# The sample group's compression pages copied in order in DRAM and read in 16 transfers

## The diff under test

At the start of the launch's work the 256 pages that the samples' compression reads are copied in DRAM, in the order of their use, into a scratch tensor `cmp_pages` of 16 half samples x 128 partitions x 16 KB. GpSimd copies the first 128 pages in a program beside the projection (from the moment the normed rows are there, four pages to a pace mark); SyncE copies the other 128 at the end of its program in the prompt's attention, after it has started the load of the first gate weights, and waits there for the copies of both. Each copy moves one page as 128 pieces of 1 KB. Each half sample is then read with one transfer of 2 MB, 16 KB for each partition, without page numbers. The first-layer weights of the compression (1 MB) come from an input laid out on the host as the tile holds them, in one transfer in place of four.

```diff
@@ -43,6 +43,9 @@
 Q_B, KV_C, KV_S, KV_W, G_N, Q_M, IN_W = 1092, 1604, 1860, 2116, 2372, 2396, 2908
 
 S_QA, S_QB, S_QM, S_KA, S_KS, S_KW, S_KI, S_QI, N_SLOT = 0, 4, 8, 12, 14, 16, 18, 19, 21
+
+
+HALF_PAGES, PAGE_GROUP = DB * NPAGE // 2, 4
 
 
 def bucket_bounds():
@@ -550,6 +553,12 @@
             sp.dma_start(k.gate_bh[:], k.s["gates"].rearrange("b (h c) -> (b h) c", c=3)).then_inc(k.gates_in, 16)
             sp.dma_start(k.o["win_kv_s"][:, 0:WIN - 1], k.i["cache_win_kv"][:, 1:WIN]).then_inc(k.stores("old_rows"), 16)
         sp.dma_start(k.first_w, k.block_of("w_gate", 0)).then_inc(k.first_w_in, 16)
+        ids = k.kc_t[0:1, 0, :HALF_PAGES].bitcast(I32)
+        k.page_ids(sp, "sp", ids, HALF_PAGES)
+        sp.wait_ge(k.page_ids_in["sp"], 16)
+        k.copy_pages(sp, "sp", ids, HALF_PAGES, HALF_PAGES, 2 * HALF_PAGES)
+        for name in ("pool", "sp"):
+            sp.wait_ge(k.pages_out[name], 16 * HALF_PAGES)
         sp.wait_ge(k.gates_in, 16)
         sp.wait_ge(k.stores("old_rows"), 16)
 
@@ -1119,6 +1128,8 @@
         with self.ctx:
             self.store_sems = {n: nc.alloc_semaphore(name=f"stored_{n}") for n in ("new_rows", "old_rows", "mem_rows", "y_even", "y_odd", "y_sample")}
             self.first_w_in, self.gates_out, self.gates_in = (nc.alloc_semaphore(name=n) for n in ("first_w_in", "gates_out", "gates_in"))
+            self.page_ids_in = {n: nc.alloc_semaphore(name=f"page_ids_in_{n}") for n in ("pool", "sp")}
+            self.pages_out = {n: nc.alloc_semaphore(name=f"pages_out_{n}") for n in ("pool", "sp")}
             self.constants()
             xT = self.sb("xn_t", [P, KD, NCOL])
             self.xT = xT
@@ -1223,6 +1234,18 @@
         self.beside = None
         return first, tables, rows
 
+    def page_ids(self, eng, name, table, first):
+
+        eng.dma_start(table, bass.AP(self.i["page_table"].tensor, first, [[0, 1], [1, HALF_PAGES]])).then_inc(self.page_ids_in[name], 16)
+
+    def copy_pages(self, eng, name, table, first, lo, hi):
+
+        for e in range(lo, hi):
+            page = eng.value_load(table[0:1, e - first:e - first + 1], min_val=0, max_val=NPOOL - 1)
+            n, k = e // (NPAGE // 2), e % (NPAGE // 2)
+            eng.dma_start(self.s["cmp_pages"][n, :, 2 * PAGE * k:2 * PAGE * k + 2 * PAGE],
+                         self.i["cache_cmp_kv"][bass.ds(page, 1)].rearrange("a p w -> (a p) w")).then_inc(self.pages_out[name], 16)
+
     def project(self, ctx, first):
         pr = self.pr = self.sb("proj", [P, NT, IN_W], F32, ctx)
         self.project_heads(pr)
@@ -1289,6 +1312,18 @@
                 @block.sync
                 def _(sp):
                     load(sp, 0)
+            self.beside.next_step = 20
+            with self.block(40, apart=True) as block:
+                @block.gpsimd
+                def _(pool):
+                    ids = self.qs_t[0:1].rearrange("p a b -> p (a b)").bitcast(I32)
+                    pool.wait_ge(self.mixed_in, 2 * NT)
+                    self.page_ids(pool, "pool", ids, 0)
+                    pool.wait_ge(self.page_ids_in["pool"], 16)
+                    for m in range(0, HALF_PAGES, PAGE_GROUP):
+                        yield m / HALF_PAGES
+                        self.copy_pages(pool, "pool", ids, 0, m, m + PAGE_GROUP)
+
             self.beside.next_step = 5
             with self.block(62) as block:
                 @block.sync
@@ -1729,8 +1764,7 @@
     def sample_compress_weights(self, ctx, wts):
         i = self.i
         w2 = self.sb("cs_w2", [P, P], F32, ctx)
-        table = self.sb("cs_table", [1, DB * NPAGE], I32, ctx)
-        weights_in, table_in, zeroed = (self.gather_sem(f"cs_{n}") for n in ("weights_in", "table_in", "zeroed"))
+        weights_in, zeroed = (self.gather_sem(f"cs_{n}") for n in ("weights_in", "zeroed"))
         with self.block() as block:
             @block.vector
             def _(dve):
@@ -1738,21 +1772,17 @@
 
             @block.sync
             def _(sp):
-                sp.dma_start(table[:], bass.AP(i["page_table"].tensor, 0, [[0, 1], [1, DB * NPAGE]])).then_inc(table_in, 16)
-                for c in range(2):
-                    for j in range(2):
-                        src = bass.AP(i["w_cmp1"].tensor, (2 * c + j) * STRIDE * DH * HID, [[HID, P], [2 * DH * HID, STRIDE // 2], [1, HID]])
-                        sp.dma_start(wts[:, c, :, HID * j:HID * j + HID], src).then_inc(weights_in, 16)
+                sp.dma_start(wts.rearrange("p c r n -> p (c r n)"), i["w_cmp_pairs"]).then_inc(weights_in, 16)
                 sp.wait_ge(zeroed, 1)
                 for c in range(2):
                     half = slice(DH * c, DH * c + DH)
                     sp.dma_start(w2[half, half], i["w_cmp2"][c]).then_inc(weights_in, 16)
-        return w2, table, weights_in, table_in
+        return w2, weights_in
 
     def compress_samples(self, tmp, wts, weights, part):
 
         nc, i, ident = self.nc, self.i, self.ident
-        w2, table, weights_in, table_in = weights
+        w2, weights_in = weights
         tag = "cs"
         kc_t, vc, peh = self.kc_t, self.vc, self.cmp_peh
         NBUF, HALF = 3, NCH_S // 2
@@ -1782,16 +1812,11 @@
             with self.block(COMPRESS) as block:
                 @block.sync
                 def _(sp):
-                    sp.wait_ge(table_in, 16)
                     for n in range(2 * DB):
                         if n >= NBUF:
                             yield at((n - NBUF) // 2, 0.1 + 0.5 * ((n - NBUF) % 2))
                             sp.wait_ge(part_mm, n - NBUF + 1)
-                        for k in range(NPAGE // 2):
-                            e = NPAGE // 2 * n + k
-                            page = sp.value_load(table[0:1, e:e + 1], min_val=0, max_val=NPOOL - 1)
-                            sp.dma_start(ch[:, n % NBUF, k].rearrange("p c r g n -> p (c r g n)"),
-                                         i["cache_cmp_kv"][bass.ds(page, 1)].rearrange("a p w -> (a p) w")).then_inc(page_in[n % NBUF], 16)
+                        sp.dma_start(ch[:, n % NBUF].rearrange("p k c r g n -> p (k c r g n)"), self.s["cmp_pages"][n]).then_inc(page_in[n % NBUF], 16)
 
                 def keep(eng, copy, done, parity):
                     def run(u, h):
@@ -1809,8 +1834,8 @@
                 def _(pe):
                     def first(n):
                         if n == 0:
-                            pe.wait_ge(weights_in, 96)
-                        pe.wait_ge(page_in[n % NBUF], 16 * (NPAGE // 2) * (n // NBUF + 1))
+                            pe.wait_ge(weights_in, 48)
+                        pe.wait_ge(page_in[n % NBUF], 16 * (n // NBUF + 1))
                         if n >= 2:
                             pe.wait_ge((part_act, part_dve)[n % 2], n // 2)
                         for c in range(2):
@@ -4208,7 +4233,7 @@
 _FLAT = {"cache_a_kv": 3, "cache_win_kv": 3}
 _SCRATCH = [("gate8", (6, DB, 512)), ("bias_back", (16, 640)), ("bias_pos", (PAST + P, 16)), ("gates", (DB, 24)), ("score", (DB, PAST)),
             ("self_logit", (3, DB, HQ)), ("bias_head", (16, PAST)), ("cand", (P, TOPA_S)), ("bar", (DB,)), ("w8", (DB, IH)),
-            ("h", (SEQ, D))]
+            ("h", (SEQ, D)), ("cmp_pages", (2 * DB, P, 2 * PAGE * NPAGE // 2))]
 
 
 def kernel(**inputs):
@@ -4242,6 +4267,9 @@
             a = _np.ascontiguousarray(a).reshape(6, P, 4 * 512)
         if name in ("w_out", "w_pq"):
             a = _np.ascontiguousarray(a.reshape(KD, P, 2, 512).transpose(2, 1, 0, 3)).reshape(2, P, KD * 512)
+        if name == "w_cmp1":
+            pairs = a.reshape(2, 2, STRIDE // 2, 2, DH, HID).transpose(3, 4, 0, 2, 1, 5)
+            put("w_cmp_pairs", _np.ascontiguousarray(pairs).reshape(P, -1))
         if name == "cmp_pe":
             a = _np.ascontiguousarray(a.transpose(0, 2, 1))
         if name == "sub_keys":
```

## The program it belongs to

```python
n_ch = L // 16                       # strided blocks, length 32, stride 16
cmp_all = concat([cache_cmp_kv[page_table].reshape(8, 4096, 2, 2, 64), kv_cmp])   # 8 x 32 pages
ch = cmp_all.reshape(8, n_ch, 16, 2, 2, 64)
h = sum(einsum('bnrgcd,crdh->bngch', ch, w_cmp1[:, j])[:, j:j + n_cmp] for j in range(2))
kv_c = norm_k(einsum('bngch,chd->bngcd', gelu(h + pe_h), w_cmp2))
...
y = einsum('nhk,nhkd->nd', g * gelu(einsum('nhkd,nd->nhk', u_tab[e], x)), v_tab[e])  # experts
```

## Where the time went without the edit

| | |
|---|---|
| median of 3 runs | 2380.23 us (2372.84 to 2398.56) |
| the profiled execution's own time | 2387.47 us |
| its span | 2385.8 us |
| TensorE busy / weight loads | 1768.8 us (74%) / 975.5 us (41%) |
| VectorE, ScalarE, GpSimd busy | 1732.4, 702.2, 841.8 us |
| HBM read, written | 713.17 MB, 11.61 MB |
| GpSimd's queue of DMAs | 577.16 MB, 60.1% of 16 engines' span |
| SyncE's queue of DMAs | 139.44 MB, 16.0% |

### Its profile

One profiled execution on the slowest core, in us unless ns is written; L12 is line 12 of the kernel. 1 busy time (PEld: TensorE's weight loads), 2 busy tenths in 40 slices (PEclk: granted clock), 3 DMA queues, 4 the chain that ended last, 5 costly groups with the idle time before them and its releaser, 6 DMA issues. The chain is left out here.

```text
span 2385.8 us, 25204 instructions
## 1 busy us (share of the span) xinstructions
PE 1768.8 (74%) x6715; PEld 975.5 (41%) x6715; DVE 1732.4 (73%) x3933; ACT 702.2 (29%) x2087; POOL 841.8 (35%) x833
## 2 busy tenths in 40 slices
PE   7989998988799888966775956687564354965355
PEld 3367566653344344322224933454332223551021
DVE  2553677521579988999998899777568885786975
ACT  2011356630144534333432212233222131321222
POOL 1000143310033333444545532263327775332451
PEclk9999979999899999988996577798776575557777
DMA  5132330046199999899999999999989899899987
GB/s 153 50 103 71 103 134 2 2 189 270 40 401 419 418 422 414 330 404 353 404 421 372 418 357 383 342 345 379 351 312 403 329 400 417 347 349 425 420 354 308
DMA packets 167945, 722.40 MB, mean 303 GB/s; under 512 B 36074, under 2 KB 79667, under 8 KB 95803
## 3 DMA queue, kind: packets, MB, share of 16 engines
q0 software_dynamic: 84384, 577.16, 60.1%
q1 hardware_dynamic: 81698, 139.44, 16.0%
q10 hardware_dynamic: 1720, 4.19, 0.5%
HBM read 713.17 MB, written 11.61 MB: 304 GB/s over the span
## 5 line engine op out<-in xcount | busy, mean ns | idle before, releaser
L3973 ACT ACTIVATE ex_coef<-ex_dots 128x1 f32<-128x1 f32 x512 | 103.9, 203 | 991.9 <-DVE ex_dots L3950 941.5
L3916 POOL DMA_INDIRECT ex_pairs<-in_uv_tab,e_idx x147 | 192.5, 1309 | 407.4 <-issue 169.8
L3916 POOL DMA_INDIRECT branch_rows_t<-in_uv_tab,e_idx x159 | 180.3, 1134 | 250.1 <-DVE heads_t L3945 144.4
L3916 POOL DMA_INDIRECT heads_t<-in_uv_tab,e_idx x146 | 175.2, 1200 | 237.4 <-DVE heads_t L3945 135.7
L3950 DVE CUSTOM_DVE_ANT_0 branch_rows_t<-branch_rows_t,heads_t 128x1024 f32<-128x1024 f32 x159 | 193.7, 1221 | 52.1 <-DMA branch_rows_t<-in_uv_tab,e_idx 51.2
L3950 DVE CUSTOM_DVE_ANT_0 ex_pairs<-ex_pairs,heads_t 128x1024 f32<-128x1024 f32 x147 | 179.2, 1221 | 58.3 <-DMA ex_pairs<-in_uv_tab,e_idx 57.1
L3950 DVE CUSTOM_DVE_ANT_0 heads_t<-heads_t 128x1024 f32<-128x1024 f32 x146 | 178.1, 1221 | 43.2 <-DMA heads_t<-in_uv_tab,e_idx 42.0
L1327 PE MATMUL in_acc<-in_w,xn_t 128*128 128x512 f32 (+3 forms) x448 | 169.7, 535 | 5.9 <-issue 2.9
L4007 PE MATMUL ex_y_ps<-ex_pairs,heads_t 128*128 128x512 f32 x204 | 113.4, 686 | 68.7 <-ACT heads_t L3980 68.3
L3975 ACT ACTIVATE ex_coef<-ex_coef,e_gate 128x1 f32<-128x1 f32 x512 | 150.8, 295 | 16.6
L4007 PE MATMUL ex_y_ps<-branch_rows_t,heads_t 128*128 128x512 f32 x224 | 120.1, 666 | 45.1 <-ACT heads_t L3980 40.6
(11 more groups left out here) (792 smaller groups left out, 3452.5 us busy)
## 6 DMA issues: line engine op xcount, KB each, us to landing
cs_ch<-in_cache_cmp_kv SPq DMA_DIRECT2D x256, 128.0 KB, 7.7
fq_wg<-in_w_gate SPq DMA_DIRECT2D x9, 2048.0 KB, 12.1
fq_wb<-in_w_branch SPq DMA_DIRECT2D x9, 1024.0 KB, 16.3
in_w<-in_w_in SPq DMA_DIRECT2D x4, 2048.0 KB, 10.8
fs_blocks<-in_w_branch SPq DMA_DIRECT2D x6, 1024.0 KB, 19.5
heads_t<-in_w_mem_kv SPq DMA_DIRECT2D x4, 1024.0 KB, 7.1
bias_t<-tmp_bias_back SPq DMA_DIRECT2D x4, 1024.0 KB, 10.1
ex_pairs<-in_w_gate SPq DMA_DIRECT2D x2, 2048.0 KB, 27.4
```

Source lines behind the costliest of these rows:

```text
L3916: pool.indirect_dma_start(out=pair(s), out_offset=None, in_=i["uv_tab"], in_offset=bass.IndirectOffsetOnAxis(ap=idx[:, t, m:m + 1], axis=0 ...
L3973: act.activation(c, dots[:, t, m:m + 1], ACT.Gelu_apprx_tanh).then_inc(gelu_done, 1)
```

## Forecast, written ahead of the run

The DMA engines were taken to bound the compression. Page reads (21 us), late pages (5 to 8 us) and weights (perhaps 2 us) made 28 us together; 2380 - 28 + 1 for added cost gave 2353 us, range 2325 to 2386 us.

## On the chip

The changed kernel took 2371.78 us (median of 17 runs, 2364.75 to 2376.49) against 2381.94 us of the kernel before in its 17 runs. The two medians differ by 10 us. The profiled execution took 2373.88 us, with a span of 2372.3 us.

The account below looks back on a forecast made before the run.

Parts of the forecast that it names:

- over 1% faster: Whole kernel: the likeliest of three outcomes, chance 0.54, against 0.33 for within 1% and 0.13 for slower by over 1%.
- the weights: Samples' compression: reading its weights in long pieces saves perhaps 2 us.
- DMA time bounds the stretch: Samples' compression, 385 us: DMA engines busy 95% bound it; pages take 81 us in place of 102, 21 us less.
- late pages: Samples' compression: TensorE waits for late pages, with the gathers behind it; 5 to 8 us of the idle time comes back.
- the copies fit into free time: GpSimd's half falls where it is idle, SyncE's 113 us inside its 184 us wait; slower projection loads may cost 1 to 2 us.
- The rival with copies that outlast the attention: SyncE's half takes 226 us, outlasting the attention by some 45 us; about 2397 us in all; no chance of its own given.
- what is gained in the compression reaches the end: After the compression: all later stretches follow the gathers, so the 28 us saved reach the kernel's end.

## Afterwards

### Why the prediction was right in its direction and wrong in its size

The forecast was 2353 us, 27 us faster, and over 1% faster as the likeliest case; it came to 2371.78 us, about 13 us faster by the ratio. The time lies in the given range of 2325 to 2386 us, but the gain is less than half of the forecast.

**What made the measured time.** Before, SyncE started the 256 page transfers one in 1.43 us and had only 21.7 us of waits for free buffers in the whole compression, so the starts came late and not the buffers. In the last third of it TensorE stood 40.6 us before three half samples whose pages were late, and its in-order queue held the experts' products and with them the gathers. The 16 reads of 2 MB leave as soon as a buffer is free (SyncE waits 312 us for them) and come in time, and that third went from 163.3 to 131.8 us. In the two thirds before it the change gives 16.6 us back (273.6 us for 257.0): 7 us of it because the first three reads start at once and crowd the gathers, 9 us where more of the pages are now read. Around this, the copies cost about 4 us and the weights in one transfer bring about 3 us. How much of the gain is the smaller number of transfers and how much the register loads that went with them is not shown: 256 transfers at fixed addresses, without register loads and copies, came to 0.9954 of the kernel before (0.9935 to 0.9974), and 16 transfers with pieces as short to 0.9941 (0.9918 to 0.9964).

**Failed: DMA time bounds the stretch, so 21 us less of it are 21 us off the end.** The DMA time itself was forecast well, 81 us for the pages and 84 measured, from 102. But with 27 MB of the reads left out altogether (some 68 us of DMA time) the kernel took only about 30 us less than the changed one. A DMA share of 0.95 over 385 us hid 20 of the 512 expert steps in which VectorE was busy nearly all the time (77 us): they took 79.2 us with all reads and a DMA share of 1.03, and 79.2 us with those reads left out and a share of 0.79. Behind them DMA time does count, but not one for one: leaving the reads out took about 15 us off each of the last two thirds of the changed kernel. And two kernels whose pages took 101 and 82 us of the DMA engines, in pieces of 1 KB and of 16 KB and both in 16 transfers without copies, took 404.6 and 405.5 us for the compression and 0.9941 and 0.9929 of the kernel before. The long pieces lost there what the next point costs: with 16 KB pieces and the second and third read held back, the compression took 398.1 us.

**Missed: what faster reads push aside.** The prediction let the pages go faster and the gathers stay as they were. The first three reads, 6 MB started within 1.4 us, left VectorE without rows, and 8 steps took 33.5 us in place of 26.1. With the second and third read held behind a wait those steps took 26.1 us again, and the compression 398.1 us for 405.4; the kernel took 2365.57 us, 0.9929 of the kernel before, which the noise of the times does not tell from the 0.9946 of the changed kernel. The 9 us that the middle third loses go with pages read earlier: 14.68 MB of them fall into it in place of 11.81. With no pages in it that part took 145.7 us, with 11.81 to 13.14 MB in pieces of 1 KB 151.7 to 156.0 us, and with 14.68 MB in pieces of 16 KB 160.9 to 163.1 us, with and without the copies. So the copies are not the cause; whether it is the larger amount or the longer pieces is not shown.

**Mis-sized: late pages.** The prediction gave the waits for late pages 5 to 8 us, from the idle 5% of the DMA engines. The waits sum to 40.6 us, and the third part fell by 31.5 us when they ended. Of these an estimated 13 us are pages that are now read earlier (4.25 MB at the 329 GB/s that the pages had before), which leaves some 18 us, over twice the term. The row to read was the wait of TensorE for the page tile, with the waits of GpSimd for TensorE under it, not the idle share of the DMA engines.

**Right: the copies fit into free time.** Forecast 1 us, measured about 4 us (0.9929 without them, 0.9946 with them) and 5 us when added to the kernel before (1.002); both are near the noise. SyncE's half was forecast at 113 us and took 162 us, and ended 16 us before the other engines had. The forecast had made a rate of 148 GB/s of a wait of 27.6 us for the copy of the window rows, but a wait is only the end of a copy and gives no rate; the 162 us came from the starts, 1.27 us each. The rival with copies that outlast the attention was nearer than the sum had it: one tenth more would have been enough.

**Right: the weights.** 2 us were forecast; the steps where they are loaded took 16.0 us for 19.3. **Right too: what is gained in the compression reaches the end.** The steps behind it took 572.0 us for 571.5.

The Trainium skill ("Perfetto Trace Analysis", section "DMA Optimizations") says that larger DMA sizes use the bandwidth better, and calls this the primary optimization when HBM utilization is high and the kernel is bound by DMA. The trace agrees on the first half, 33.56 MB in 82 us for 101. The condition is what this case turns on, and by the runs above it held in a part of the compression only.

### What to carry to other kernels

Cut a stretch into parts before naming its bound, and where two resources look full in a part, leave the disputed traffic out in one run: that told VectorE's pace from that of the DMA engines. Look also at the waits of the engine that starts the transfers: if it hardly ever waits for a free buffer, its starts are what is late. Before pricing a faster transfer ask what shares the engines with it, since a large read that comes early can cost the stream that feeds the pacing engine more than it saves. And for a transfer that feeds an in-order queue, price its lateness by the waits in that queue and behind it, not by the idle share of the DMA engines.

### What the runs showed of the hardware

Copies from DRAM to DRAM whose address comes from a register were paced by their starts. The forms of the 128 copies of SyncE and of GpSimd (min/median/max in ns, first and last start in us), and SyncE's queue from 330 to 493 us (packets, MB, share of 16 engines):

```profile
L1246 POOL DMA_DIRECT2D tmp_cmp_pages<-in_cache_cmp_kv x128: 523/523/574, 64.8 to 213.3; - x128
...
L1246 SPq DMA_DIRECT2D tmp_cmp_pages<-in_cache_cmp_kv x128: 493/493/832, 329.8 to 491.4; - x128
```

```profile
q1 hardware_dynamic: 18354, 16.72, 31.6%
```

SyncE started one copy in 1.27 us (161.6 us for 127) and the DMA engines were busy for under a third of it, with 2.3 us from issue to landing. So the 104 GB/s that came out (128 KB in 1.27 us) were set by the starts and not by the DMA engines.
